# Sums of squares of a two-block layer: rounded products for the attention's queries, one product for each linear head

### Which function is being tuned?

```python
def rms_norm_2(x, g):            # mean of squares over the last axis
    ...
qx = apply_rope_2(rms_norm_2(split_heads(aq, N_Q_HEADS, HEAD_DIM), q_norm), cos, sin)   # 8 heads of 128
...
def gla_output(o, gate, g_norm):                                                        # 4 heads of 256
    o = jnp.moveaxis(o, 1, 2)
    y = rms_norm_2(o, g_norm) * jax.nn.silu(split_heads(gate, GLA_HEADS, GLA_DV).astype(jnp.float32))
    return y.reshape(*y.shape[:2], GLA_HEADS * GLA_DV).astype(gate.dtype)
```

### What does the change do?

For the queries, ScalarE squares the bank twice: once into a rounded tile `q_sq_hi`, once into the fp32 tile `p_sq`. VectorE subtracts the two into a rounded remainder `q_sq_lo`, and TensorE adds up two fp32r products with a rounded copy of the ones. For the linear heads VectorE adds the second half's squares to the first, and TensorE multiplies the sum once. The new tiles lie in space that was free.

```diff
+        squares_at = fixed.at
...
+        q_region = Region(squares_at, ARENA)
+        ones_r, q_sq_hi, q_sq_lo = (q_region(n, [P, w], F32R) for n, w in (("ones_r", P), ("q_sq_hi", T), ("q_sq_lo", T)))
...
             def sum_q(j):
 
                 pe.wait_ge(acc_free[0], ACC0["gqa"][0] + 2 * j + 2)
-                nc.tensor.matmul(bank(0), ones[:], p_sq[:, 0:T], start=True, stop=True).then_inc(sem("q_sums"), 1)
+                nc.tensor.matmul(bank(0), ones_r[:], q_sq_hi[:], start=True, stop=False)
+                nc.tensor.matmul(bank(0), ones_r[:], q_sq_lo[:], start=False, stop=True).then_inc(sem("q_sums"), 1)
...
             def take_q(j):
...
+                nc.scalar.activation(q_sq_hi[:], bank(0), ACT.Square)
                 nc.scalar.activation(p_sq[:, 0:T], bank(0), ACT.Square).then_inc(sem("q_squared"), 1)
...
+            nc.scalar.activation(ones_r[:], ones[:], ACT.Copy)
             take_q(0)
...
             def turn_q(j):
                 dve.wait_ge(sem("q_squared"), j + 1)
...
                 st.wait()
+                nc.vector.tensor_tensor(q_sq_lo[:], p_sq[:, 0:T], q_sq_hi[:].bitcast(F32), ALU.subtract)
                 turn(bank(0), 0, p_cos[:], acc_free[0])
...
         def gla_squares_sum(pe, h):
 
-            pe.wait_ge(sem("gla_squared"), h + 1)
+            pe.wait_ge(sem("gla_squared"), 2 * h + 2)
             pe.wait_ge(sem("level_taken"), (h + 1) * HEAD_LEVELS)
-            for c in range(2):
-                ins_ = nc.tensor.matmul(bank(5), ones[:], gla_sq(h)[:, c], start=c == 0, stop=c == 1)
-            ins_.then_inc(sem("gla_sums"), 1)
+            nc.tensor.matmul(bank(5), ones[:], gla_sq(h)[:, 0], start=True, stop=True).then_inc(sem("gla_sums"), 1)
...
+            def sum_squares(h):
+
+                dve.wait_ge(sem("gla_squared"), 2 * h + 1)
+                nc.vector.tensor_tensor(gla_sq(h)[:, 0], gla_sq(h)[:, 0], gla_sq(h)[:, 1], ALU.add).then_inc(sem("gla_squared"), 1)
...
                 copy_v(h, 0)
                 copy_v(h, 1)
+                if h:
+                    sum_squares(h - 1)
                 gla_taken(dve, ("q", h, 0), 0)
...
             for h in range(GLH):
                 head(h)
+            sum_squares(GLH - 1)
             scaled(GLH - 1)
```

### Where does the old version spend its time?

The page is one execution under the profiler, slowest core; times in us unless marked ns, Lnnn a source line. Parts: engine busy times, 40 slices in busy tenths (PEclk is TensorE's granted clock), DMA queues, the critical chain, the costliest instruction groups (busy, mean ns, idle before and its releaser), DMA issues.

```text
span 1789.1 us, 25255 instructions
## 1 busy us (share of the span) xinstructions
PE 1729.0 (97%) x9077; PEld 1404.0 (78%) x9077; DVE 1053.6 (59%) x1604; ACT 807.7 (45%) x1374; POOL 731.9 (41%) x795
## 2 busy tenths in 40 slices
PE   8999999998999999999999999999999999999999
PEld 6777777776778667778888888888888878888887
DVE  6688786677637874456659848766633352322322
ACT  4445363466546664346652254564532342323231
POOL 3644545443543014321114432233244645555554
PEclk9999999999999999999999999999999999999999
DMA  6342432211222001211028721112133323333333
GB/s 206 94 119 93 119 93 78 76 60 47 74 83 89 13 25 50 71 36 36 25 76 272 229 60 48 36 48 60 48 82 95 95 74 102 95 95 94 102 98 106
DMA packets 214800, 152.13 MB, mean 85 GB/s; under 512 B 8061, under 2 KB 190342, under 8 KB 214694
## 3 DMA queue, kind: packets, MB, share of 16 engines
q1 hardware_dynamic: 201758, 125.50, 24.4%
q10 hardware_dynamic: 12936, 25.21, 4.1%
HBM read 148.59 MB, written 2.10 MB: 84 GB/s over the span
## 4 chain that ended last, share of the span: by engine, by line
PE 63%; issue 12%; DVE 9%; POOL 8%; ACT 7%; DMA 1%; POOLq 0%; DVEq 0%; ACTq 0%; SPq 0%
PE ps L659 13%; PE ps L663 13%; PE ps L660 13%; POOL wl L609 8%; PE ps L3118 3%; PE ps L3120 3%; PE ps L3117 3%; PE ps L2192 2%; PE ps L2174 2%; PE ps L1649 1%; ACT wh L622 1%; PE ps L1617 1%; PE ps L2181 1%; PE ps L2688 1%; PE ps L2722 1%
## 5 line engine op out<-in xcount | busy, mean ns | idle before, releaser
L609 POOL TENSOR_TENSOR wl<-raw,wh 128x256 fp32r<-128x256 f32 (+1 forms) x775 | 708.4, 945 | 997.6 <-ACT wh L622 997.6
L659 PE MATMUL ps<-ah,wh 128*128 128x512 f32 (+1 forms) x1144 | 459.0, 401 | 13.4 <-ACT gate_u L2761 4.2
L663 PE MATMUL ps<-ah,wl 128*128 128x512 f32 (+1 forms) x1144 | 447.5, 391 | 0.3
L660 PE MATMUL ps<-al,wh 128*128 128x512 f32 (+1 forms) x1144 | 446.5, 390 | 0.0
L622 ACT ACTIVATE wh<-raw 128x1024 fp32r<-128x1024 f32 (+1 forms) x220 | 230.6, 1049 | 305.2 <-PE ps L663 167.5
L659 PEld LDWEIGHTS ps<-ah,wh 128*128 128x128 f32 (+1 forms) x1144 | 213.9, 187 | 68.5 <-issue 12.2
L663 PEld LDWEIGHTS ps<-ah,wl 128*128 128x128 f32 (+1 forms) x1144 | 213.8, 187 | 49.7 <-POOL wl L609 2.1
L660 PEld LDWEIGHTS ps<-al,wh 128*128 128x128 f32 (+1 forms) x1144 | 214.2, 187 | 43.6 <-issue 1.4
L659 PE MATMUL ps<-bh,wh 128*128 128x512 f32 (+1 forms) x332 | 133.3, 402 | 5.8 <-DVE resid L1472 2.6
L663 PE MATMUL ps<-bh,wl 128*128 128x512 f32 (+1 forms) x332 | 130.6, 393 | 2.1 <-POOL wl L609 2.0
L660 PE MATMUL ps<-bl,wh 128*128 128x512 f32 (+1 forms) x332 | 129.5, 390 | 0.0
(11 more groups left out here) (452 smaller groups left out, 3054.8 us busy)
## 6 DMA issues: line engine op xcount, KB each, us to landing
raw<-w_mlp SPq DMA_DIRECT2D x64, 512.0 KB, 3.9
raw<-w_in SPq DMA_DIRECT2D x52, 512.0 KB, 3.8
raw<-ssm_w_in SPq DMA_DIRECT2D x40, 512.0 KB, 3.9
ada_late<-w_ada ACTq DMA_DIRECT2D x16, 1024.0 KB, 6.4
ada_raw<-w_ada ACTq DMA_DIRECT2D x16, 512.0 KB, 4.1
raw<-ssm_w_out SPq DMA_DIRECT2D x16, 512.0 KB, 3.4
raw<-mla_w_in SPq DMA_DIRECT2D x11, 512.0 KB, 3.9
raw<-mla_w_out SPq DMA_DIRECT2D x8, 512.0 KB, 3.9
```

Of the source, the lines that this page charges most:

```text
L609: nc.gpsimd.tensor_tensor(wl[:, s, part], raw[:, s, part], wh[:, s, part].bitcast(F32), ALU.subtract).then_inc(lo_ready, LOW_PIECES * (par ...
L659: nc.tensor.matmul(dst, w_hi[k], x_hi[k], start=k == 0, stop=False)
L660: nc.tensor.matmul(dst, w_hi[k], x_lo[k], start=False, stop=False)
L663: ins = nc.tensor.matmul(dst, w_lo[k], x_hi[k], start=False, stop=k == n - 1)
```

### What were the times without the change?

| | before |
|---|---|
| time, median of 3 runs | 1792.51 us (1792.10 to 1792.96) |
| span of the profiled execution | 1789.1 us |
| TensorE busy (matmul) | 1729.0 us, 97% |
| TensorE weight loads | 1404.0 us, 78% |
| VectorE busy | 1053.6 us, 59% |
| ScalarE busy | 807.7 us, 45% |
| GpSimd busy | 731.9 us, 41% |
| share of the chain that ended last | TensorE 63%, issue 12%, VectorE 9%, POOL 8%, ScalarE 7% |

### What was expected?

TensorE was taken to bound both places; queries -0.4 us, three linear heads -2.6 us and the last +3.0 us sum to 0.0 us, and some 0.5 us for the ones' copy and first Square gives 1793.0 us, range 1790.0 to 1796.2 us.

### Did it help?

| | before | changed |
|---|---|---|
| time, median of four runs each | 1792.48 us (1792.10 to 1792.96) | 1801.37 us (1800.56 to 1802.26) |
| span of the profiled execution | 1789.1 us | 1800.1 us |

A forecast was written before the change was run, and what follows sets the result against it.

The forecast's parts named there:

- The price of the products: Query sums in the attention: two rounded products cost 0.46 us against 0.86 us plain, saving 0.40 us, eight times, 3.2 us at most.
- a stall in the first heads: Attention, first heads: VectorE is already late there and a stall grows by 0.6 us; queries -0.4 us in all.
- a remark without a number: Attention queries: the logarithm that frees the bank also comes later; no size given.
- Three linear heads: Linear heads before the last: each sum drops a 0.86 us plain product, VectorE having idle time early; -2.6 us.
- The last linear head: Its addition stands behind head 2's low part, so TensorE idles 3.9 us, less 0.86 us saved: +3.0 us.
- that POOL split: After the last linear head: the POOL split at 1302.93 moves with the last rstd, gating and ScalarE's next split.
- The rival: Longer ScalarE and VectorE chain delays every query 0.3 us; idle 3.9 us lowers TensorE's clock: about 1797 us; slower 0.11.
- The copy of the ones and the longer first Square: Ahead of a weight split: these two additions cost some 0.5 us.

### Why was the prediction wrong?

The kernel took 1801.4 us, where 1793.0 us (1790.0 to 1796.2) was forecast. The main cause is the attention: the second Square and the subtraction that each query now needs lie on a ring of work, in which TensorE hands over to ScalarE and VectorE and then waits for them, that was already nearly as long as TensorE's own work of a head, so each head takes 19.5 us instead of 18.52 us. The queries' half alone made the kernel 6.0 us slower, and with the Square and the subtraction kept but the plain product put back it was 6.1 us slower. The second cause is the last linear head, 4.8 us in the trace, where TensorE first stood idle and then ran at half its clock, against 1.9 us that the other linear heads win.

**The price of the products was nearly right, the path behind them was not followed far enough.** The prediction said that two rounded products save 0.40 us a query, that 0.3 us of it is given back because the sum starts later, that a stall in the first heads grows by 0.6 us, and that the queries gain 0.4 us in all. By these terms alone the gain lies between 0.2 and 0.5 us. The first query did save 0.4 us. In the later ones the sum started later by 0.27 us and the pair of products, behind that wait, took 0.56 us instead of 0.46 us, so 0.30 us was saved. The stall did grow by 0.6 us (the changed kernel's trace lagged behind that of before by 1.1 us after the first sum and by 1.7 us at the second). The step that failed is the count for every later query, which stopped at the sum: a gain of about 0.1 us a head was counted where a head came to cost 1.0 us more. VectorE and ScalarE work through a fixed order, and 1.1 us (Square 0.49 us, subtraction 0.63 us) put in front of the rotation of the next query also delays all that stands behind it: the gain, the maximum, the exponential, the logarithm, and the high and low part of the finished head, whose bank the next outputs wait for. TensorE met three further waits in one head, 0.2 us at the projection (for the logarithm), 0.5 us at the outputs (for the low part) and 0.2 us at the scores. The prediction named the first of them only, as a remark without a number, and put the others at nothing.

**How the ring could have been seen.** These are rows of the kernel before, three of its timeline and one of its chain of waits:

```profile
860.33 0.60 ACT L2255 ACTIVATE p_sq<-ps 128x512 f32<-128x512 f32 x1
...
867.91 0.69 DVE L2422 TENSOR_TENSOR bl<-ps,bh 128x512 fp32r<-128x512 f32 x1 [0.20 <-ACT bh L2292]
...
878.85 0.60 ACT L2255 ACTIVATE p_sq<-ps 128x512 f32<-128x512 f32 x1
```
```profile
869.26 1.34 PE ps L2192 x12
```

A Square starts at 860.33 and the low part of the finished head ends at 868.60, 8.3 us later; TensorE's outputs, which need it, start at 869.26 and its next projection is done when the next Square starts at 878.85, 9.6 us. Together that is 17.9 us of a period of 18.52 us, and TensorE's pieces took up to 0.4 us more (10.0 us) once it had to restart after waits. The slack was thus between 0.2 and 0.7 us, and 1.1 us were added. Two runs measured the ring: with the second Square alone the period was 18.87 us and the kernel 2.4 us slower; with 0.63 us less TensorE work a head and nothing added the period only fell to 18.45 us. The kernel's time then was 0.9 us lower, which is not clear of no change, so the period is what shows the ring. A TensorE that is busy 97% of the time with a chain of waits all in matmuls looked like the only limit of this stage, and was one of two. The Trainium skill, "Perfetto Trace Analysis", section "Optimization Strategy", advises to find the gaps on the limiting engine and the semaphore that each waits for. The trace of the changed kernel agrees that this leads to the cause: six waits for the low part, 1.8 us, where there was one of 0.4 us. In the trace before, the gap could not be seen, since the ring was still hidden behind TensorE's own work.

**Three linear heads: 2.6 us were forecast, 1.9 us came.** The prediction let each of the three sums drop a product of 0.86 us without a wait. That saving is there. For the third sum VectorE is late with the addition, behind a low part and two copies, and TensorE waits 0.73 us. The prediction had taken VectorE to be idle at this point of each head.

**The last linear head: 3.0 us were forecast, 4.8 us came.** The prediction had TensorE idle for 3.9 us in front of this sum, less the 0.86 us saved. The idle time was placed rightly: the addition stands behind a low part that waits for ScalarE, and the sum, at 1303.29, began 3.9 us later than the 1293.20 of before and the lag of 6.2 us would have it (the trace gives 3.7 us of it as idle time). What the sum left out is the clock. After those 3.7 us of idle time the granted clock was 0.50, that is 1.2 GHz, and matmuls came at 0.42 us instead of 0.23 us until some 5 us after the sum's start. By the lag behind the kernel before, which went from 6.2 to 11.8 us over this product, that cost 2.5 us on top of the 3.9 us less 0.86 us. The next product took 0.7 us back, since the kernel before had waited there for POOL's low part of a weight unit and the late one no longer had to; what stays is the missing 1.8 us. The prediction had the clock only in its rival, and it had that POOL split moving with the rest. The idle time and the low clock were the same with the linear heads' half alone, and with the addition moved ahead of that low part both were gone, and the whole change cost 5.2 us instead of 8.9 us.

**The rival.** The strongest way to slower, at 1797 us, named both mechanisms, a longer ScalarE and VectorE chain and the low clock. It gave the chain 0.3 us a query where a head costs 1.0 us: 2.4 us for all eight, where the attention lost 6.2 us, which is most of the 4.4 us by which its time was off.

**The copy of the ones and the longer first Square** had been put at 0.5 us. The trace shows no such cost: the first query's lag fell from 1.5 to 1.1 us, as the saved 0.4 us has it.

What stays open: the queries' half and the linear heads' half, timed alone, add up to 7.2 us (6.0 and 1.2), the steps in the traces to 9.1 us, and the whole change was timed at 8.9 us. The intervals cover this. The traces offer a reason that is not shown: the kernel before has a stretch of low clock between 1200 and 1220 us, worth 1.6 us, that no trace with the changed linear heads has, and the whole change has one of 1.5 us between 1140 and 1160 us that the linear heads' half alone does not have.

### What carries over to other kernels?

Where an engine is 97% busy and others feed it in a loop, add up the loop too, from where the engine hands over, through the fixed order of the others, to where it takes back and hands over again: if that sum is near the period, a cheaper product is worth only the difference, and work given to the less busy engines costs all of its time beyond that difference in every round (1.1 us added cost 1.0 us here). Work added to an in-order engine belongs ahead of what waits there for a third engine: the same addition cost 3.7 us of idle TensorE behind a low part that waited for ScalarE, and 0.3 us ahead of it. In this kernel an idle time of nearly 4 us on TensorE had a second price, 2.5 us at the low clock that followed. And time that is won at one wait can be lost at the next: with the last linear head's addition moved ahead, the shorter sum only made TensorE wait 0.5 us longer for POOL.

### What did the runs show of the hardware?

- A plain fp32 product of 128 by 512 holds TensorE for 0.86 us in two recorded passes, a rounded one for 0.23 us, so two rounded ones are 0.40 us cheaper. Behind a wait the pair took 0.56 us, and only 0.30 us was saved.
- After 3.7 us without work TensorE's granted clock was 0.50 (1.2 GHz) in both kernels that had that wait, and 1.00 in the kernel in which the wait was gone. The Trainium skill, "TensorE: Matmul & The Clock Gate", section "What's actually happening", says that the throttled state is the default and that activity releases it; these traces agree.
- Stretches of low clock also came and went elsewhere, each of these worth 1.1 to 1.6 us. One at 404 to 408 us (0.57) is in the trace of the changed kernel alone, in unchanged code, so it is chance. Those in the linear stage are less so: between 1200 and 1220 us one stands in four of five traces with the linear heads as before (0.86 between 1200 and 1210 us in the kernel before) and in none of three with the changed heads, and between 1140 and 1160 us in two of these three (0.91 and 0.92 in the changed kernel). Two single traces of this kernel should therefore be compared stage by stage; the ends alone can differ by 1.5 us for no reason of the change, and a change can also move such a stretch. What stood ahead of the one in the kernel before were two waits of 0.5 and 1.2 us on TensorE; the clock was 0.50 between 1208 and 1210 us.
